# Two channel blocks of gelu at a time in the sample half's recurrent mixer

### What is the reference?

```python
def rglru_mixer(h, h0, w_in, conv_w, conv_b, ga_w, ga_b, gx_w, gx_b, lam, w_out):
    x, y = jnp.split(h @ w_in, 2, axis=-1)          # (B,S,W) each
    y = jax.nn.gelu(y)
    x = conv_centred(x, conv_w, conv_b)
    xh = x.reshape(B, S, LRU_HEADS, LRU_HEAD_DIM)
    r = jax.nn.sigmoid(einsum(xh, ga_w) + ga_b)     # per direction
    ig = jax.nn.sigmoid(einsum(xh, gx_w) + gx_b)    # per direction
    log_a = -LRU_C * r * jax.nn.softplus(-lam)
    a = jnp.exp(log_a)
    bx = jnp.sqrt(-jnp.expm1(2.0 * log_a)) * (ig * x[None])
    hf_last, hf = linear_scan(a[0], bx[0], h0[:, 0], reverse=False)
    hb_last, hb = linear_scan(a[1], bx[1], h0[:, 1], reverse=True)
    out = ((hf + hb) * y) @ w_out
...
def swiglu(h, w_gate, w_up, w_down):
    return (jax.nn.silu(h @ w_gate) * (h @ w_up)) @ w_down
```

### What was edited?

Round 2 now takes the y projections and gelus of two blocks together: y(0), y(1) with four gelus, then the gates of block 0, then those of block 1, and so on. TensorE walks in pairs; ScalarE emits both blocks' gelus ahead of the first block's gates, and after that goes block by block as before (tanh, exp, square, square root). VectorE's order within the mixer is not changed. n_y and n_g give the places of the new order. In rounds 0 and 1 they give the same numbers as before. The plan is new text from the first round to round 2's end; the number of P, M, F and D is the same for every engine, and the fillers Z go from 581 to 596. In the part that holds round 2, a run of 6 is replaced by a run of 29.

```diff
+YGROUP = (2, 2, 2)
...
 def n_y(r, c, i=0):
-    return 40 * r + 10 * (c // 2) + c % 2 + 1 if r < 2 else 80 + 10 * c + i + 1
+    g = YGROUP[r]
+    return 40 * r + 5 * g * (c // g) + c % g + 1 if r < 2 else 80 + 10 * g * (c // g) + 2 * (c % g) + i + 1
 
 
 def n_g(r, c, k):
-    return 40 * r + 10 * (c // 2) + 4 * (c % 2) + 3 + k if r < 2 else 80 + 10 * c + 3 + k
+    g = YGROUP[r]
+    return 40 * r + 5 * g * (c // g) + g + 4 * (c % g) + 1 + k if r < 2 else 80 + 10 * g * (c // g) + 2 * g + 8 * (c % g) + 1 + k
...
 PLAN = {
     "pe": """
...
-        F P M2 F P M2 F P M2 F P M2 D F M2 F3 P F M2 F P M2 F M2 F P M2 F P M2 F2 D F3 M2 F P M2 F M2 F P M2 Z6 M P M F P D F3 P M2 F M2 F P M2 F P M2 F P M2 F
-        P D F3 P M F M2 F M2 F M2 F M3 F D F3 D F M2 F M2 F M2 F M2 D F5 D F D F3 M6 F12 M10 F3 M F18 M3 F2 M2 F2 D F24 M F2 D F6 M2 F2 D F6 M3 F2 D F9 D M2
...
+        F P M2 F P M2 F M2 D F M F5 P F M2 F P M2 F M2 P M P M D F4 P M2 P M2 F P M2 F P M2 F M2 F M2 Z29 F2 D F3 M2 F P M2 F M P M2 P M P F P D F P F3 M3 F
+        M2 F M2 F M2 F M2 F M F2 D F2 D F M2 F M2 F M2 D F4 D F D F4 M6 F13 M10 F3 M F18 M3 F2 M2 D F25 M F2 D F6 M2 F2 D F6 M3 F2 D F9 D M2 F2 D F3 D F5 D F
...
     "act": """
...
     "dve": """
...
-                step = 2 if r < 2 else 1
+                step = YGROUP[r]
                 for p in range(0, KC, step):
                     for c in range(p, p + step):
                         yield from yproj(c)
...
                 for p in range(0, KC, step):
                     blocks = range(p, p + step)
-                    for c in blocks:
+                    for c in range(p, p + YGROUP[r]) if p % YGROUP[r] == 0 else ():
                         for i, tt in enumerate(tts):
                             n = n_y(r, c, i)
                             e.wait_ge(S["yg_mm"], n)
```

More of the change, by code:

```diff
@@ L334 @@
         D Z28 D Z45 D Z22 D Z2 P Z6 D Z22 D Z22 D Z22 D Z8 D Z13 P7 M P M P3 M3 P M P M3 P M4 P7 M2 P M3 P M2 Z3 M3 D Z17 D Z38 D Z6 M Z2 M Z3 M Z3 M Z3 M Z3
-        M Z3 M Z2 M3 D Z25 D Z23 D Z14 M Z18 D Z5 M Z5 P M3 D Z9 D F D F M D F M F D P7 D P M P M P D P M P D M P M3 P M2 P M2 P M F6 P F2 M Z2 M Z4 M Z3 M
-        Z5 F Z6 M2 Z13 P Z8 M Z3 F Z3 M Z3 F Z3 P M2 P F5 P F2 P F2 P M2 F M2 Z9 M Z3 M Z2 F2 D F M2 Z4 F M2 Z2 F2 D F Z6 F M2 Z9 M Z3 M Z3 M Z3 M F3 D Z10 M
-        Z2 D M Z18 F2 P Z8 F2 Z5 F7 Z27 P Z26 F8 P8 Z5 F P8 M2 P F4 Z5 F P F4 P F P F P M2 F P M2 F P M2 F P M2 F M2 F5 M F P M2 F M2 F P M2 F P M2 P M F3 P
@@ L338 @@
-        F P M2 F P M2 F P M2 F M2 D F M2 F3 P F M2 F P M2 F M2 F P M2 F P M2 F2 D F3 M2 F P M2 F M2 F P M2 Z6 M P M F P D F3 P M2 F M2 F P M2 F P M2 F P M2 F
-        P D F3 P M F M2 F M2 F M2 F M3 F D F3 D F M2 F M2 F M2 F M2 D F5 D F D F3 M6 F12 M10 F3 M F18 M3 F2 M2 F2 D F24 M F2 D F6 M2 F2 D F6 M3 F2 D F9 D M2
-        F2 D F3 D F5 D F D F5 D F5 M3 F2 D F6 M3 F2 D F6 M8 D F M3 F M F2 M2 F M F M F M F M2 F M D F2 M3 D F M F2 M2 D M F M F2 M F M2 F M D F D M F M F6 M3
-        F2 M15 F3 M F15 M F32 M F16 M2 F7 M5 F M14 F M2 F M F M F M F M2 F M F2 M2 F M F M F M F M2 F M F2 M3 F M F2 M2 F M F M F M F M F5 M3 F2 M15 F3 M F14
@@ L342 @@
-        M F75 M F18 M F105 M F26
+        M Z3 M Z2 M3 D Z25 D Z23 D Z14 M Z18 D Z5 M Z5 P M3 D Z9 D F D F M D F M F D P8 M P M P D P D M P M D M P M3 P M2 P M P M F8 M2 Z6 M Z3 M Z5 F P Z8
+        M2 Z17 M Z3 F P F M Z3 F Z4 F Z2 M F M F4 P F P F P F M2 Z9 M Z3 M Z3 M F M F D F P F M2 Z9 M P M F D F3 Z4 M Z6 M Z7 M Z3 M Z3 M Z2 F M F2 D Z13 M D
+        M Z11 F2 P Z7 F2 Z7 F7 Z27 P Z25 F8 P8 Z5 F P8 M2 P M2 P F5 P F4 P F P M2 F P M2 F P M2 F P M2 F M2 F4 P F2 P M2 F M2 F P M2 F P M2 F4 M P M2 F P M2
@@ new lines @@
+        F P M2 F P M2 F M2 D F M F5 P F M2 F P M2 F M2 P M P M D F4 P M2 P M2 F P M2 F P M2 F M2 F M2 Z29 F2 D F3 M2 F P M2 F M P M2 P M P F P D F P F3 M3 F
+        M2 F M2 F M2 F M2 F M F2 D F2 D F M2 F M2 F M2 D F4 D F D F4 M6 F13 M10 F3 M F18 M3 F2 M2 D F25 M F2 D F6 M2 F2 D F6 M3 F2 D F9 D M2 F2 D F3 D F5 D F
+        D F5 D F5 M3 F2 D F6 M3 F2 D F6 M8 D F M3 F M F2 M2 F M F M F M F M2 F M D F2 M3 D F M F2 M2 D M F M F2 M F M2 F M D F M F M F2 D F4 M3 F2 M15 F3 M
+        F15 M F32 M F16 M2 F7 M5 F M14 F M2 F M F M F M F M2 F M F2 M2 F M F M F M F M2 F M F2 M3 F M F2 M2 F M F M F M F M F5 M3 F2 M15 F3 M F14 M F75 M F18
@@ L343 @@
+        M F105 M F26
     """,
     "act": """
-        S N7 M55 N3 M N M3 N M N2 M2 N2 M N2 M N M N M24 N M N2 M4 N M2 N M N M N M N M N M N M N M N M N M6 F2 M2 F M2 F M10 F M4 F2 M4 F M4 N4 M3 N M2 N2 M
-        N2 M N2 M N22 M N2 M N4 F V F V M2 F M2 V M2 F V M6 F M3 F M F M3 F M4 V M4 V M7 V M2 V M7 F M4 F M F M4 F M2 V M5 V F M4 F M F M2 F M4 F M5 V M3 V M
-        F M F M4 F M2 V M5 V F M3 V M F M2 V F M2 F M27 F N F6 N3 F2 N F N2 F N3 F N15 F N2 F N3 F3 N8 F N2 F N3 F2 N M N F N3 F N3 F N F M3 F3 M2 F5 M3 F4
@@ L348 @@
-        M3 F4 M8 F M F M F M10 F3 N4 F2 N F N2 F N3 F N4 F N3 F3 N13 F N F2 N2 F N3 F N4 F N3 F3 N M F N3 F N3 F N2 F M18 F M F M2 F M10 F4 N4 F N F N2 F N2
-        F N3 F N4 F N F2 N F N2 F N2 F N3 F N F12 N4 F N2 F N F N2 F5 N F30 N4 F2 N F4 N12
+        S N7 M55 N3 M N M3 N M N2 M2 N2 M N2 M N2 M26 N2 M N M3 N M2 N M N2 M N2 M N2 M2 N2 M4 F M4 F M F M4 F M2 F M11 F M F M4 F M4 N4 M2 N M2 N2 M N2 M N2
+        M N3 M N19 M N2 M N2 M N2 M V F V F M4 F V M2 V M3 F M F M4 F M2 F M4 F V M3 V M12 V M2 V M4 F M2 F M3 F M2 F M4 F M2 V M2 V M4 F M F M5 V M2 F V M5
@@ L350 @@
+        F M5 F M2 F M2 F M6 V M2 V M V M F V M F M F M5 F M25 F N F7 N3 F N F N2 F N2 F N16 F N2 F N3 F3 N8 F N2 F N3 F2 N M N F N3 F N3 F N F M3 F3 M2 F5 M3
+        F4 M3 F4 M8 F M F M F M10 F3 N4 F2 N F N2 F N3 F N4 F N3 F3 N13 F N F2 N2 F N3 F N4 F N3 F3 N M F N3 F N3 F N2 F M18 F M F M2 F M10 F4 N4 F N F N2 F
+        N2 F N3 F N4 F N F2 N F N2 F N2 F N3 F N F12 N4 F N2 F N F N2 F5 N F30 N4 F2 N F4 N12
     """,
     "dve": """
-        S N8 D2 N6 P7 M P3 M P5 M P3 M P2 M10 P3 M P M20 D M N D N M N6 M D P3 M D P2 M P M P M P M P M P M P M5 F4 P F M F M2 F M F M3 P M2 P M N2 M N P N P
@@ L353 @@
[L353 to L360, removed]
@@ L361 @@
-        N F2 C3 F C F C F C F C2 F2 N2 F N F2 N F N2 F N F N F46 C F4 C F C F3 C F C F3 C3 F2 N5 F N F2 N F2 N F C2 F C F C2 F C F C2 F4 N4 F N F N F N F N
-        F91 C F2 C F C F C F C2 F C F C F2 N3 F N F2 N F N F N F N F13 N F N F2 N F2 N13
+        S N8 D2 N6 P7 M P3 M P5 M P3 M P2 M10 P3 M P M20 D M N D N M N6 M P3 D P M P M D P M P M P M P M P M P M5 F4 M F2 M F M F M P M3 P M N2 M P N2 M N2 M
+        N2 M P2 F P F P M P M2 F M F2 M2 F M P F M2 F M2 F P M P3 F M3 F M F2 M2 F M F M F D M2 D M2 F3 N2 F N2 F N2 F N F N F M10 N2 F N2 F N2 F N2 F5 P N2
@@ new lines @@
+        P N4 P N2 P F2 P F P F P F2 P M2 F4 M P M F M F2 P F M F M F M2 P M F M F M F2 M2 P M2 F P F2 P F M2 F4 M2 F P F2 M F M P M F M3 P F M2 F M F2 P M2 P
+        M F2 P F M2 F2 M2 F M F2 M F2 P M F M P M2 P M2 F P F M F M F2 M2 F4 M F M F2 M F2 M F M F M F M F M F M F2 D M F D M F M F M2 F M2 F M4 C M2 F13 M2
+        C2 M4 C2 M4 C2 F C F2 N2 F N F2 N F N2 F N F2 N F2 C F C F C F C F C F C F C F C F2 M2 F N F N2 M N2 M F N F N2 F2 C F2 C3 F C F C2 F C F2 N6 F N2 F2
+        C F2 C3 F C F C2 F C N F N2 F N F N2 F N F N F24 D F D F26 M8 F M6 F M2 F M3 F M F M5 F M2 F M2 F M5 F M3 F M F M6 F M2 F M2 F M5 F M3 F M F M2 F M5
@@ new lines @@
+        F M3 F M2 F M D F M2 F M D M F M F M F2 M5 F2 M3 C M4 C2 M4 C2 M4 C3 F4 N2 F N F N F N F N2 F N F C F2 C3 F C F C F C F C F4 N F N F N F N F N F N F
+        N F2 N F2 C F C F C F C F C4 F2 N2 F3 N F N F N F N2 F N F C F2 C3 F C F C F C F C F2 N2 F N F N2 F N F N2 F4 M9 F M F M5 F M2 F M3 F M4 F M3 F M F
+        M2 F M4 F M4 F M2 F M4 F M3 F M2 F M5 F M2 F M2 F M2 F M4 F M3 F M2 F M4 F M F M F M F M F M3 F M F M3 C M4 C2 M4 C2 M4 C2 F C F2 N2 F N F2 N F N2 F
+        N F N F2 C3 F C F C F C F C2 F2 N2 F N F2 N F N2 F N F N F46 C F4 C F C F3 C F C F3 C3 F2 N5 F N F2 N F2 N F C2 F C F C2 F C F C2 F4 N4 F N F N F N F
@@ L363 @@
+        N F91 C F2 C F C F C F C2 F C F C F2 N3 F N F2 N F N F N F N F13 N F N F2 N F2 N13
     """,
     "pool": """
-        S4 R8 L8 W6 K3 R6 K6 W R8 W2 R2 W10 R9 K4 R3 W2 R4 W8 K R2 K W2 R2 W R4 W2 K W R3 K R W3 R3 W2 K W R3 W3 K R3 W4 R3 W R8 X6 W3 R2 W5 R17 W2 R5 W R9 W
+        S4 R8 L8 W6 K3 R6 K6 W R8 W2 R2 W9 R3 W R6 K4 R3 W2 R4 W8 K R2 K W3 R4 W2 R2 K W R3 K R W3 R3 W2 K W K R3 W3 R3 W5 R11 X6 W3 R2 W5 R17 W2 R5 W R9 W
         R3 W2 R3 W2 K3 R3 K R2 K2 R2 K R2 K R2 W8 R16 W8 K3 R2 K R K R K R K R K W5 R24 X2 R2 X2 R2 X R2 X R6 X R2 X R2 X R2 X
```

### What did one profiled run look like?

How to read it: one execution, slowest core, us unless ns; L and a number is a source line. 1 busy time by engine, 2 the same in 40 slices (tenths; PEclk the granted TensorE clock), 3 DMA queues, 4 the chain that set the end, 5 groups by cost and what they waited for, 6 DMA issues and landing times.

```text
span 1503.7 us, 22299 instructions; the slowest of 8 cores (1492.9 to 1503.7 us)
## 1 busy us (share of the span) xinstructions
PE 1440.6 (96%) x7123; PEld 674.7 (45%) x7123; DVE 960.1 (64%) x1421; ACT 645.8 (43%) x863; POOL 192.7 (13%) x345
## 2 busy tenths in 40 slices
PE   5998989999999799989999999999999999999997
PEld 4463434444444345334444444444444444444444
DVE  0587876767768658643339958827967537643457
ACT  2598966668787215640121125652116113201024
POOL 4200121122111110011111110011100001101000
PEclk9999999999999999999999999999999999999999
DMA  9996669357366974357463454352324536984403
GB/s 172 169 193 103 123 107 188 50 103 119 60 102 117 209 126 85 57 97 124 87 113 70 85 84 72 68 87 42 49 43 77 89 53 125 182 135 79 76 1 113
DMA packets 50066, 151.70 MB, mean 101 GB/s; under 512 B 5410, under 2 KB 11298, under 8 KB 49444
## 3 DMA queue, kind: packets, MB, share of 16 engines
q0 software_dynamic: 44032, 129.12, 51.7%
q1 hardware_dynamic: 5924, 21.15, 4.5%
HBM read 270.94 MB, written 8.42 MB: 186 GB/s over the span
## 4 chain that ended last, share of the span: by engine, by line
PE 84%; DMA 8%; issue 3%; ACT 2%; DVE 2%; POOL 0%; DVEq 0%; ACTq 0%; POOLq 0%
PE pb L874 37%; PE pb L889 19%; PE pb L739 6%; PE pb L809 4%; PE pb L625 4%; DMA ringF<-ffn_u 3%; PE pb L789 3%; PE pb L692 3%; PE pb L553 2%; DMA ringF<-ffn_d 2%; PE pb L845 2%; PE pb L706 1%; PE pb L644 1%; DMA ringF<-modw 1%; PE pb L592 1%
## 5 line engine op out<-in xcount | busy, mean ns | idle before, releaser
L874 PE MATMUL pb<-h,ringF 128*128 128x512 bf16 x2624 | 587.1, 381 | 20.6 <-DMA ringF<-ffn_u 15.3
L874 PEld LDWEIGHTS pb<-h,ringF 128*128 128x128 bf16 x2624 | 255.6, 98 | 335.4 <-issue 37.0
L889 PE MATMUL pb<-FS,ringF 128*128 128x512 bf16 x1312 | 297.2, 383 | 3.4 <-DMA ringF<-ffn_d 3.4
L997 ACT ACTIVATE tff<-pb 128x512 f32<-128x512 f32 x176 | 104.5, 595 | 420.2 <-PE pb L874 415.2
L1426 DVE SCALAR_TENSOR_TENSOR tff<-tff,pb 128x512 f32<-128x512 f32 x176 | 120.3, 683 | 151.9 <-ACT tff L997 151.8
L1437 DVE SCALAR_TENSOR_TENSOR x_fm<-pb,modT,x_fm 128x512 f32<-128x512 f32 x200 | 148.9, 748 | 106.1 <-PE pb L889 105.3
L889 PEld LDWEIGHTS pb<-FS,ringF 128*128 128x128 bf16 x1312 | 127.7, 99 | 158.4 <-issue 12.2
L1430 DVE TENSOR_TENSOR FS<-tff,pb 128x512 bf16<-128x512 f32 x176 | 120.3, 684 | 77.8 <-PE pb L874 76.0
L948 ACT ACTIVATE h<-x_fm 128x1024 bf16<-128x1024 f32 x76 | 76.7, 1048 | 106.6 <-DVE x_fm L1333 69.2
L1165 DVE SCALAR_TENSOR_TENSOR tmpn<-x_fm,amod,rstd 128x512 f32<-128x512 f32 x120 | 86.4, 746 | 24.7 <-ACT rstd L960 21.9
L974 ACT ACTIVATE h<-tmpn,modT 128x512 bf16<-128x512 f32 x120 | 83.4, 718 | 30.9 <-DVE tmpn L1165 30.7
(11 more groups left out here) (208 smaller groups left out, 1499.6 us busy)
## 6 DMA issues: line engine op xcount, KB each, us to landing
ringF<-ffn_g POOLq DMA_DIRECT2D x45, 512.0 KB, 6.4
ringF<-ffn_u POOLq DMA_DIRECT2D x45, 512.0 KB, 7.0
ringF<-ffn_d POOLq DMA_DIRECT2D x36, 512.0 KB, 7.4
ringF<-modw POOLq DMA_DIRECT2D x34, 512.0 KB, 9.4
x_fm<-xin SPq DMA_DIRECT2D x4, 2048.0 KB, 13.4
yout<-x_fm SPq DMA_DIRECT2D x12, 512.0 KB, 5.8
ringM<-lru_in POOLq DMA_DIRECT2D x20, 256.0 KB, 6.1
ringF<-ffn_d POOLq DMA_DIRECT2D x12, 384.0 KB, 5.8
```

Of the source, the lines that this page charges most:

```text
L874: mm = e.matmul(banks[b], lhsT=wv[:, kc, u.j % 2 * 128:(u.j % 2 + 1) * 128], rhs=h[:, kc, tsl(u.tt)], start=(kc == 0), stop=(kc == KC - 1))
L889: mm = e.matmul(banks[b], lhsT=wv[:, jj, u.m % 2 * 128:(u.m % 2 + 1) * 128], rhs=FS[:, jj, tsl(u.tt % 2)], start=(jj == 0), stop=(jj == u. ...
L997: e.activation(out=tff[:, 1 + u.n % 3, :], in_=banks[u.use % 4], func=AF.Tanh, scale=0.5).then_inc(S["f_tanh"], 1)
```

### How long did it take before?

| | before |
|---|---|
| median of 3 runs | 1503.56 us |
| runs | 1502.05, 1503.56, 1768.35 us |
| the profiled execution's own time | 1505.06 us |
| its span, slowest core | 1503.7 us |
| spans of the 8 cores | 1492.9 to 1503.7 us |
| TensorE (PE) busy | 1440.6 us (96%) |
| VectorE (DVE) busy | 960.1 us (64%) |
| ScalarE (ACT) busy | 645.8 us (43%) |
| TensorE's share of the chain that ended last | 84% |
| fillers Z, in the span (L553) | 581 matmuls |

### What was expected?

TensorE was taken to bound the kernel where the change acts. From 1503.6 us, +2.5 for round 2's fillers, minus about 1 saved elsewhere and up to 1.3 at the end gave about 1505 us, range 1497 to 1512.

### Faster or slower?

The kernel needs nearly the same time, 0.22% more.

The changed kernel takes 1508.12 us in the median of 20 runs, the kernel before 1504.79 us in 20 runs beside them. The ratio is 1.0022 with a 95% interval of 1.0012 to 1.0032: slower by 3.3 us, beyond the noise and far inside 2%.

A forecast was written before the change was run, and what follows sets the result against it.

The forecast's parts named there:

- The sum: Whole kernel: +2.5 us for round 2's fillers, minus about 1 saved elsewhere, minus up to 1.3 at the stage's end.
- the fillers: TensorE in round 2: a run of 29 in place of 6 costs 2.5 us, with almost no idle time to hide it.
- the end of the stage: An earlier mixer could win up to 1.3 us waiting for the last MS; FFN weights still wait behind x's reload.
- ScalarE's 5.1 us: Round 2, ScalarE: paired gelus drop four table loads of 1.283 us, about 5.1 us, none on the path setting the end.
- almost no idle time: TensorE in round 2: busy 44.88 of the first 45 us and 54.14 of the last 55 before 485 us.
- The saving elsewhere: Fillers saved outside round 2's run of 29 take about 1 us off the time.
- The strongest way to slower: Round 2: TensorE sits out ScalarE's passes before second blocks' gates, some 9 us in four pairs: 37 us, 1541 us; slower: 0.02.

### Why was the prediction right, and where its sum was off?

**The whole.** 1505 us was forecast, with 1497 to 1512, and no change of 2% either way. Measured were 1508.1 us against 1504.8 beside it, a ratio of 1.0022 [1.0012, 1.0032]. The frame held, and for the reason given: what the change takes off ScalarE is not on the path. The sum said +1.4 us and the chip +3.3. That it came so near was in part luck: of its three terms the fillers were charged for a cost that is not theirs, the one for the end of the stage did not come, and the largest effect of the change, uncovered waits that the new order mostly covers again, is in none of them.

**The main cause.** Pairing takes the two y projections (one for each tile) away from each odd block, and they were the work with which TensorE covered weight loads and ScalarE's and VectorE's passes of round 2. Put in alone, with every other item in its old order, the pairing made the kernel 1.0115 [1.0097, 1.0134] times as long, 17 us; TensorE was not busy for 14.0 us of round 2's stretch (from round 1's last output projection to round 2's last gate matmul, some 205 us), against 2.5 before. The new plan text of round 2 wins back most of that: pairing and round 2's new order together took 1.0044 [1.0030, 1.0057], 6.6 us. The new order of the first two rounds alone took 0.9994 [0.9985, 1.0003], not told apart from no change, though the mean span of the four longer cores was 1.6 us shorter. The changed kernel holds both parts and stands at 1.0022; their product, 1.0038, agrees with it within the intervals.

**ScalarE's 5.1 us.** The prediction had four table loads of 1.283 us going, and none of that on the path. Right on both: ScalarE ran 77 table loads for 81 and was busy for 4.6 us less, and the time went up. The Trainium skill, on the page "ScalarE: Activation LUTs", section "What ACT_TABLE_LOAD costs", gives about 1283 ns for the load, which this trace repeats to the nanosecond, and about 1380 ns of drain beside it. No drain is seen here: ScalarE's instruction before one load ends at 417.09 us, the load runs from 417.16 for 1.28 us, and the exp starts at 418.46.

**The fillers.** This term of the sum was wrong. The prediction charged 23 more fillers in round 2 as 2.5 us of work in a stage without idle time. With those 23 taken out of the changed kernel it took 1.0024 [1.0006, 1.0042], no less. They stand where TensorE has nothing to do: on one core the load of the FFN's u weights is issued at 416.16 us and used at 423.37, and without the fillers the wait for them grew from 0 to 2.0 us to 4.1 to 4.6 on the four later cores. So they are not what costs. What does, at least in part, is the stretch of 5.4 us without work that they fill. The prediction read "almost no idle time" from the trace of before, in which the order was another; a run of 29 fillers in a new plan should have been read as the mark of a gap that the new order makes.

**How much that gap is worth.** Taking away fillers and wait there (by letting those matmuls read weights that were already loaded) brought 1.0006 [0.9996, 1.0016], while the same edit in the kernel before left it at 1.0005 [0.9996, 1.0014]. Moving 3.5 us of mixer work into it brought 1.0013 [1.0001, 1.0024]. So one gap is about 1.3 to 2.4 us of round 2's cost, with intervals that touch those of the changed kernel. The rest was not isolated. The traces name two candidates. On the four later cores the changed kernel waits 1.5 to 2.5 us for the FFN's down weights near 475 us. No core shows that wait before 490 us in the kernel before, nor with the pairing in the old order, nor with the first rounds' new order alone; it appears only where round 2 has its new order, which was never run without the pairing. And after some of the pauses, not all, the granted clock was at half for a few microseconds, so that 16 matmuls took 5.30 us for 3.61.

**The end of the stage.** Up to 1.3 us were to be won on the last MS. None was: on the slowest core of the profiled executions that wait went from 1.32 to 2.27 us, on the mean of the four later cores from 1.1 to 2.9. The waits for FFN weights behind the reload of x stayed, as forecast: 4.03 and 2.22 us before, 6.45 and 0.24 after.

**The saving elsewhere.** The sum took off about 1 us for 8 fillers saved elsewhere. Only 3 of them are in the first rounds, 0.3 us, and 5 in round 2 itself, yet the first rounds' new order shortened the cores' mean spans by 1.6 to 2.3 us. So the sign was right and the owner probably wrong; where in the first rounds it comes from was not tried.

**The strongest way to slower.** The prediction's rival had TensorE sit out ScalarE's exp, square and square root passes in all four pairs, 37 us, 1541 us. With the old plan kept, pairing did starve TensorE, by 17 us in all, and only part of it by waits for ScalarE and VectorE; as much were waits for weights. The new plan text kept the change from being that.

### What carries over to other kernels?

On an engine that is 96% busy, look at what each item covers before moving it: here moving every second y projection one block sooner saved 5.1 us on an engine with room and uncovered 17 us of loads and latencies on the full one, of which a new order won back about three fifths. Fillers in a fixed plan can be a sign and not a price; take them out in one run, and if the time stays, look for the load or result behind them. A change that comes with a new schedule is at least two changes, and the two can have opposite signs, so cut them apart before crediting either.

### What did the runs show of the hardware that had not been expected?

Idle time of TensorE was in places paid for twice. In the run without the 23 fillers a wait of 4.05 us was followed by 16 matmuls in 6.33 us; behind 29 fillers and a wait of 2.0 us they took 5.30 us on one core, and behind the fillers and 0.27 us they took 3.61 us on another. The granted clock shows why: on the first core it was 0.50 (1.2 GHz of 2.4) from 421.5 us, during the wait, to 428.3; on the second TensorE had been idle for 2.0 us, worked for 1.1 us at full clock and then had 0.50 from 424.5 to 427.9. Waits of the same length were not always followed by it: on another core of the changed kernel the matmuls behind 1.91 us of waiting ran at full speed, and in the kernel before all eight cores kept 1.00 through round 2 with single waits of up to 1.9 us.

In every profiled execution four of the eight cores enter round 2 later than the other four (277.5 to 279.5 us against 267.1 to 271.5 in the changed kernel), and which four it is differs from one execution to the next. It is not any four: in all nine profiled executions exactly one of cores 0 and 1 is late, one of 2 and 3, one of 4 and 5, one of 6 and 7, and the four longest spans are divided like that in 126 of the 130 executions behind the ratios whose spans are on record core by core. What decides between the two of a pair was not tried. In the profiled executions the change lengthened the stretch by 4.1 us on the later ones and by 2.0 us on the others (203.9 to 205.9), and only the later ones set the time. Over the timed executions the difference is sharper: the four longer spans are 1503.6 us on the mean in the changed kernel and 1500.2 in the kernel before (as it ran beside the experiments), the four shorter ones 1491.0 and 1490.9.
